# The expert stage's TensorE program: 16 experts written out, or a loop of pairs of experts

### Which function is being tuned?

```python
D_MODEL = 2048; N_EXPERTS = 16; D_EXPERT = 1024

def expert_choice_ffn(x, w_router, w_gate, w_up, w_down):
    B, n, D = x.shape
    cap = EC_CAPACITY_FACTOR * n // N_EXPERTS          # 128 latent, 32 context tokens
    logits = jnp.einsum('bnd,de->ben', x, w_router, preferred_element_type=jnp.float32)
    aff = jax.nn.softmax(logits, axis=1)
    g, idx = lax.top_k(aff, cap)
    xs = jax.vmap(lambda xb, ib: xb[ib])(x, idx)
    hcur = jax.nn.silu(jnp.einsum('becd,edf->becf', xs, w_gate)) * jnp.einsum('becd,edf->becf', xs, w_up)
    ys = jnp.einsum('becf,efd->becd', hcur, w_down) * g[..., None].astype(x.dtype)
    return jax.vmap(lambda yb, ib: jnp.zeros((n, D), yb.dtype).at[ib.reshape(-1)].add(yb.reshape(-1, D)))(ys, idx)
```

### What was edited?

TensorE's program of the expert stage becomes a hardware loop over pairs of experts, seven passes for experts 0 to 13; experts 14 and 15 stay written out. Inside the loop the number of the expert is an expression of the loop's counter, so each semaphore wait compares with a value computed from it. Work, order and tiles are the same.

```diff
             for r in range(NGR):
                 turn_xs(0, r, FIRST_XBANKS[r])
-            for e in range(E):
-                expert(e, e % 2, e == E - 1)
+            with pe.Fori(0, E // 2 - 1) as i:
+                expert(i * 2, 0)
+                expert(i * 2 + 1, 1)
+            expert(E - 2, 0)
+            expert(E - 1, 1, True)
```

### What did one profiled run look like?

How to read it: one execution, slowest core, us unless ns; L and a number is a source line. 1 busy time by engine, 2 the same in 40 slices (tenths; PEclk the granted TensorE clock), 3 DMA queues, 4 the chain that set the end, 5 groups by cost and what they waited for, 6 DMA issues and landing times. The chain is left out here.

```text
span 3749.8 us, 59144 instructions
## 1 busy us (share of the span) xinstructions
PE 3517.3 (94%) x22128; PEld 2883.8 (77%) x22128; DVE 2202.3 (59%) x3714; ACT 1709.4 (46%) x2443; POOL 595.6 (16%) x517
## 2 busy tenths in 40 slices
PE   5899999999989999999999589999999999999991
PEld 3799999999988888878888556777677767766771
DVE  5745554545556666642222666666666666666673
ACT  3611111011157777621110566666666666666662
POOL 0000000000064646301010101120101111212110
PEclk8899999999989999999999799999999999999996
DMA  9543344343465656464642668888888888888876
GB/s 375 181 136 133 128 134 140 120 140 127 133 204 145 201 153 194 136 257 151 222 145 85 274 248 295 295 295 295 295 295 295 295 295 294 296 295 295 295 281 249
DMA packets 381021, 826.76 MB, mean 220 GB/s; under 512 B 27392, under 2 KB 167072, under 8 KB 353184
## 3 DMA queue, kind: packets, MB, share of 16 engines
q1 hardware_dynamic: 355232, 702.28, 53.5%
q0 software_dynamic: 25600, 121.93, 10.0%
HBM read 717.18 MB, written 108.00 MB: 220 GB/s over the span
## 5 line engine op out<-in xcount | busy, mean ns | idle before, releaser
L2210 DVE TENSOR_TENSOR e_wlo<-e_raw,e_whi 128x1024 fp32r<-128x1024 f32 x512 | 596.0, 1220 | 101.1 <-ACT e_whi L2138 95.8
L2138 ACT ACTIVATE e_whi<-e_raw 128x1024 fp32r<-128x1024 f32 x512 | 505.8, 1050 | 136.6 <-DMA e_raw<-in_w_up 88.2
L2349 PE MATMUL ps<-e_whi,e_xhi 128*128 128x512 f32 x1024 | 413.3, 404 | 1.5 <-DVE e_wlo L2210 1.5
L2349 PE MATMUL ps<-e_wlo,e_xhi 128*128 128x512 f32 x1024 | 399.7, 390 | 0.0
L2349 PE MATMUL ps<-e_whi,e_xlo 128*128 128x512 f32 x1024 | 398.6, 389 | 0.0
L549 PE MATMUL ps<-hhi,p_whi 128*128 128x428 f32 (+1 forms) x1536 | 381.9, 357 | 8.3 <-DVE p_wlo L481 8.3
L499 DVE SCALAR_TENSOR_TENSOR p_acc<-p_modraw,cT,p_acc 128x256 f32<-128x256 f32 x960 | 386.6, 479 | 0.3 <-DMA p_modraw<-in_w_mod 0.3
L549 PE MATMUL ps<-hlo,p_whi 128*128 128x428 f32 (+1 forms) x1536 | 382.4, 357 | 0.0
L549 PE MATMUL ps<-hhi,p_wlo 128*128 128x428 f32 (+1 forms) x1536 | 380.1, 356 | 0.0
L429 ACT ACTIVATE p_whi<-p_raw 128x1024 fp32r<-128x1024 f32 x64 | 67.9, 1060 | 602.7 <-DMA p_raw<-in_w_in 586.6
L2210 DVE TENSOR_TENSOR e_wlo<-e_raw_third,e_whi 128x1024 fp32r<-128x1024 f32 x256 | 299.1, 1221 | 65.5 <-ACT e_whi L2138 61.7
(11 more groups left out here) (267 smaller groups left out, 6000.4 us busy)
## 6 DMA issues: line engine op xcount, KB each, us to landing
e_raw<-in_w_gate SPq DMA_DIRECT2D x96, 1024.0 KB, 5.3
e_raw<-in_w_up SPq DMA_DIRECT2D x96, 1024.0 KB, 7.8
p_modraw<-in_w_mod SPq DMA_DIRECT2D x128, 512.0 KB, 3.5
e_raw_third<-in_w_down SPq DMA_DIRECT2D x64, 1024.0 KB, 7.0
e_raw<-in_w_down SPq DMA_DIRECT2D x64, 1024.0 KB, 6.5
m_raw<-in_w_mod SPq DMA_DIRECT2D x16, 2048.0 KB, 13.2
p_raw<-in_w_in SPq DMA_DIRECT2D x64, 512.0 KB, 4.7
o_raw<-in_w_out SPq DMA_DIRECT2D x16, 2048.0 KB, 9.2
```

The source lines that it names most:

```text
L2138: nc.scalar.activation(whi[:, c % 2, f], raws[c % RAWS][:, f], ACT.Copy).then_inc(w_hi_made, 1)
L2210: nc.vector.tensor_tensor(wlo[:, c % 2, f], raws[c % RAWS][:, f], whi[:, c % 2, f].bitcast(F32), ALU.subtract).then_inc(w_lo_made, 1)
L2349: last = nc.tensor.matmul(ps[:, bank, :], x, w[:, c % 2, f], start=(k == 0 and i == 0), stop=(k == of - 1 and i == 2))
```

### How fast was the old version?

| | before |
|---|---|
| median of 3 runs | 3751.47 us (3746.46 to 3752.74) |
| profiled execution | 3751.47 us, span 3749.8 us |
| TensorE busy | 3517.3 us (94%), 22128 matmuls |
| VectorE busy | 2202.3 us (59%) |
| ScalarE busy | 1709.4 us (46%) |
| instruction queues | 2.02 MB and 0.54 MB of 826.76 MB moved |

### What did the forecast say?

The prediction took TensorE to bound the expert stage. It summed 3751.5 + 1 to about 3752 us, from six returns at 1.3 us and computed waits at 0 to 3 us; range 3744 to 3766 us.

### What happened to the run time?

The edit cost 0.57% of the run time.

The changed kernel takes 3774.38 us (3766.33 to 3778.49, 6 runs) beside 3752.10 us before; the ratio is 1.0057, 95% interval 1.0044 to 1.0070. It is 22 us slower. The profiled execution took 3774.3 us, its span is 3772.6 us.

A forecast was written before the change was run, and what follows sets the result against it.

The forecast's parts named there:

- What bounds the stage: Expert stage, 2300 to 3640 us: TensorE sets the pace, busy 300.00 of 300.00; only a change in its feeding moves the stage.
- The computed waits: Expert stage, fourteen experts: about 83 waits per expert on values computed from the loop's counter, taken at 0 to 3 us.
- The price of a return: Expert stage: six returns to the loop's head, at the 0.21 us seen in the attention loop, cost 1.3 us.
- What the instruction queue was used for: Whole kernel: instruction queues carried 2.6 of 827 MB; removing roughly 7/8 of the stage's instruction text delays no transfer that matters.
- The rival named in the prediction: Expert stage: each of 12 groups per expert shows 0.21 us, adding 35 us, 3787 us; chance of slower 0.16.

### Why was the prediction wrong?

**What bounds the stage: right.** TensorE was busy without a gap in the expert stage, 300.00 of 300.00 us, and everything that the change cost was TensorE standing or running slow there.

**The computed waits cost nothing: right.** The prediction gave the waits on computed values 0 to 3 us (its sum of 3752 us then left them out; with them it would have been 3753 to 3756). A kernel with the same kind of waits in fifteen experts, looping over single experts, took 1498.87 us for the stage; the same kernel with TensorE's program written out took 1498.95 us.

**The price of a return: wrong, and this is the step that failed.** The prediction read it from two other loops of this kernel, where a return showed 0 and 0.21 us, and put six returns at 1.3 us. They cost 18.5 us standing. Both loops that it read have short bodies: counting matmuls and weight loads, about 600 instructions in the projection and about 950 in attention. The new body, two experts, has 2544, about 2700 with waits and registers (an estimate, as are the lengths below), and TensorE no longer holds its beginning when it returns. **This is the main cause of the measured 22 us: at each of six returns TensorE stood about 3.1 us until the loop's head had been fetched again.** What shows it:

- In the changed kernel one packet of 16 KB of the instruction queue q8 starts at each of the six returns, 0.4 to 0.7 us after the start of the last transposes ahead of the gap. TensorE's next matmul starts 3.0 to 3.2 us after that packet has started, and another packet follows 3.3 to 3.9 us after the first, where in the kernel before 14 to 25 us lie between two.
- With a body of one expert (about 1350 instructions) in the same stage, each of 14 returns took 0.52 or 0.53 us from the last transposes of an expert to its successor's first context group, as in straight code, instead of about 3.6, and the instruction queue q8 moved nothing from 2363 to 3500 us. The kernel took 3750.17 us, 1.0005 (0.9995 to 1.0015) of the kernel before.
- With five blocks of columns in the body of the projection's loop (about 3050 instructions) instead of one, returns that had been free showed gaps of 2.67 and 2.54 us, and q8 moved 14 packets of 16 KB in a pass instead of none.
- With three blocks in that body (about 1850 instructions) all four returns cost, 14.3 us together, half clock included.
- With a body of four experts, two returns instead of six, the kernel took 3759.72 us, ratio 1.0030 (1.0018 to 1.0043); two gaps of 3.1 us stood in the trace.

A rule bears on this. The Trainium skill (Runtime: NRT & Kernel Launch, Instruction fetch mechanics) says that a taken branch whose target isn't in the current window of two pages, 32 KiB, makes the engine wait until the target page has been fetched. The gaps of 2.5 to 3.1 us here, with a packet in each, agree with the wait. The size of the window does not come out: an expert in straight code takes five packets of 16 KB, and yet the 14 returns of the body of one expert were free. The measurement decides.

**The clock behind the gap: left out.** After three of the six gaps TensorE was granted about half its clock, mostly 1.2 GHz instead of 2.4, for about 3.3 us (0.57 of full speed from 2749.00 to 2752.50 us), and the next group of 32 narrow matmuls took 3.2 to 3.5 us instead of 1.93. That is 4.2 us, nearly all of the rest. 18.5 + 4.2 = 22.7 of the 23.2 us by which the stage grew.

**What the instruction queue was used for: the wrong question.** The prediction looked at its 2.6 MB as traffic, found it too little to delay other transfers, and expected less of it. It was the evidence for the missing step. The trace of the kernel before has no q8 packet between 306 and 363 us, while the projection's loop ran, and 10 for every two experts in straight code. From this a reader sees that short loops are held, and must ask whether 160 KB of instructions per pass would be. Instead of shrinking, q8 rose from 123 to 135 packets, two more for each of the six returns. (The text of the stage's program shrank by 3/4, from sixteen experts to the four that are written; the prediction said 7/8. Nothing hung on it.)

**The rival named in the prediction** also forecast a slower kernel, but for another reason: it expected computed waits to show behind every context group, 35 us. Its direction came true, its mechanism did not: at the nine experts that start without a return, the context group still starts 0.52 or 0.53 us after the transposes, the stage has no gap put down to issue but the six, and for all its computed waits together 0.5 us is left.

### What carries over to other kernels?

Before a long straight program is made a loop, count the instructions of one pass (matmuls and weight loads each) and look whether the instruction queue was silent during the loops that the kernel already has. With waits and registers (estimates), a TensorE body of about 1350 returned for nothing; bodies of about 1850, 2700, 3050 and 5400 stood 1.7 to 4 us at a return, and the clock may drop on top. A price read from one loop holds for another only if its body is as short.

### What was not expected of the hardware?

- A gap on a TensorE that had been busy throughout often brought half clock behind it: at three of six returns of the changed kernel (the first, third and fifth, with gaps of 2.95, 3.02 and 3.02 us; behind gaps of 3.02 to 3.10 us the other three kept full clock), at both of the body of four experts and both of the body of five blocks. With the body of three blocks it came behind gaps of 3.95, 1.95 and 1.72 us (granted 0.50 from 896.2 to 899.0 us, behind the last) and not behind the one of 1.70 us. What decides it isn't shown.
- From the start of the packet at the gap to TensorE's next matmul it took 2.6 to 3.2 us at all 14 returns with a long body, in both stages. The packet itself took 0.9 to 1.4 us of that; 1.3 to 2.1 us more passed before the matmul. The DMA engines were busy while most of these packets moved (share 0.88 to 1.06 at the six of the changed kernel, 0.82 and 1.00 at the two of the body of five blocks), so what a return costs on idle DMA engines isn't shown.
- With the body of three blocks the gaps ranged from 1.70 to 3.95 us in one execution. The longest had its packet start 2.3 us later than the others; why it started later stays open.
